# Norms that multiply x by its gain first, two late modulation slabs, and an early split of four merged chunks

### What is the reference?

```python
def _rmsnorm(x, g):
    return x * rsqrt(mean(x * x, axis=-1) + EPS) * g

def _layer(x, cond, ...):
    mod = silu(cond) @ w_mod + b_mod
    sh1, sc1, g1, sh2, sc2, g2 = split(mod, 6)
    h = _rmsnorm(x, g_mix) * (1 + sc1) + sh1
    ... = split(h @ w_in)                   # attention, conv, window, pool, gates
    x = x + g1 * (sum_k(gates_k * (br_k @ w_br_k)) @ w_o)   # the sum over k is "merged"
    h2 = _rmsnorm(x, g_ffn) * (1 + sc2) + sh2
    a, b = split(h2 @ w_gu)
    x = x + g2 * ((silu(a) * b) @ w_down)
```

### What was edited?

The gain `g * (1 + scale)` of a whole norm is computed at once and earlier; ScalarE multiplies each chunk of x by it into `xg` right after it has squared the chunk. In the second norm of each layer, and in the norm between the layers, VectorE then multiplies `xg` by the broadcast factor in place, ScalarE adds the shift for the high part, and VectorE adds the shift and subtracts the high part. The first norm of layer 0 keeps its form. Unit 3 of a layer is split within the norm ahead of the layer. VectorE's dot products are 36 instead of 34 and sit one unit earlier; the late slabs are two instead of three, one asked for at `down` unit 6 and the other at unit 12. Chunks 0 to 3 of `merged` are split at units 8 to 11 of the last branch. The loop over the last two branches is written out on TensorE, ScalarE and VectorE.

```diff
-DOTS = 34
+DOTS = 36
+TAIL = (48 - 8 - DOTS) // 2
@@ plan
+    for d in range(4):
+        hooks[AC + 8 + d].append(("merged", d))
-    hooks[F + 3].append(("cond_next", 0))
+    hooks[F + 1].append(("cond_next", 0))
     for x in range(2):
-        hooks[F + 3].append(("load_next", x))
+        hooks[F + 1].append(("load_next", x))
-    for x in range(4):
-        hooks[F + 5 + 2 * x].append(("dot_next", x))
-        hooks[F + 5 + 2 * x].append(("load_next", x + 2))
-    for x in range(16, 20):
-        hooks[F + 5 + 2 * x].append(("dot_next", x))
+    for x in [0, 1, 2, 3, 16, 17, 18, 19]:
+        hooks[F + 4 + 2 * x].append(("dot_next", x))
         hooks[F + 5 + 2 * x].append(("load_next", x + 2))
     for x in range(20, DOTS):
-        at = base["down"] + 1 + 2 * (x - 20)
+        at = base["down"] + 2 * (x - 20)
         hooks[at].append(("dot_next", x))
         if x + 2 < DOTS:
-            hooks[at].append(("load_next", x + 2))
-    hooks[base["down"] + 4] += [("load_tail_next", x) for x in range(3)]
+            hooks[at + 1].append(("load_next", x + 2))
+    for x in range(TAIL):
+        hooks[base["down"] + 6 + 6 * x].append(("load_tail_next", x))
@@ TensorE, ScalarE, VectorE
-                with pe.Fori(0, 2) as it:
+                for it in range(2):
@@ TensorE, between the layers
                     tail(0)
+                    statistics(l + 1, 0)
                     tail(1)
-                    statistics(l + 1, 0)
-                    tail(2)
                     broadcast(l + 1, 0)
@@ ScalarE
+            def merged_chunk(l, d):
+                act.wait_ge(*merge_done(l, 16 + d))
+                act.mul(br_hi[:, d, :], merged[:, d, :], 0.5).then_inc(merged_hi.sem, 1)
@@ ScalarE, square, behind the activation
+                if k < 8:
+                    if k == 0:
+                        act.wait_ge(*gain_ready(l, 4))
+                    gained(l, k, 1)
+                else:
+                    with act.If(l < DEPTH - 1):
+                        if k == 8:
+                            act.wait_ge(*gain_ready(l + 1, 3))
+                        gained(l, k, 0)
+            def gained(l, k, which):
+                for c, part in enumerate((LAT, CTX)):
+                    ins = act.mul(xg[:, k % 8, part], x[:, k % 8, part], gain[:, which, k % 8, c:c + 1])
+                ins.then_inc(x_gained.sem, 1)
@@ ScalarE
+            def renorm(l, which):
+                shift = (M_SH1, M_SH2)[which]
+                for d in range(DC):
+                    act.wait_ge(*x_normed(l, 8 * which + d))
+                    for c, part in enumerate((LAT, CTX)):
+                        ins = act.activation(h_hi[:, d, part], xg[:, d, part], ACT.Identity, bias=modc[:, shift + d, c:c + 1])
+                    ins.then_inc(h_hi_ready.sem, 1)
+                    if which == 0 and d == 4:
+                        split(l, LOOKAHEAD)
@@ ScalarE and VectorE, slot
-                else:
+                elif n:
                     split(l, n + LOOKAHEAD, it, per)
@@ ScalarE, behind the branches
-                for d in range(DC):
-                    act.wait_ge(*merge_done(l, 16 + d))
-                    act.mul(br_hi[:, d, :], merged[:, d, :], 0.5).then_inc(merged_hi.sem, 1)
+                for d in range(4, DC):
+                    merged_chunk(l, d)
@@ VectorE
+            def merged_chunk(l, d):
+                dve.wait_ge(*merged_hi(l, d))
+                lo_part(br_lo[:, d, :], merged[:, d, :], br_hi[:, d, :], 0.5).then_inc(merged_split.sem, 1)
+            def renorm(l, which):
+                shift = (M_SH1, M_SH2)[which]
+                def low(d):
+                    dve.wait_ge(*h_hi_ready(l, 8 * which + d))
+                    for c, part in enumerate((LAT, CTX)):
+                        ins = dve.scalar_tensor_tensor(h_lo[:, d, part], xg[:, d, part], modc[:, shift + d, c:c + 1],
+                                                       h_hi[:, d, part].bitcast(F32), ALU.add, ALU.subtract)
+                    ins.then_inc(h_ready.sem, 1)
+                for d in range(DC + 1):
+                    if d == 0:
+                        dve.wait_ge(*x_bcast(l, which))
+                    if d < DC:
+                        dve.wait_ge(*(x_gained(l, d) if which else x_gained(l - 1, 8 + d)))
+                        dve.tensor_tensor(xg[:, d, :], xg[:, d, :], tr[:, 0, 0:T], ALU.mult).then_inc(x_normed.sem, 1)
+                    if d:
+                        low(d - 1)
@@ VectorE, between the layers
                     mean_square(l + 1, 0)
                     vectors(l + 1, (l + 1) % DEPTH)
-                    norm(l + 1, 0)
-                    for j in range(3):
+                    renorm(l + 1, 0)
+                    split(l + 1, LOOKAHEAD)
+                    for j in range(TAIL):
```

More of the change, by code:

```diff
@@ L353, in program @@
         h_lo = place("h_lo", [P, DC, T], F32R)
-        tail_h1 = place("tail_h1", [P, SLAB], at=place.end - DC * T * 4)
+        xg = place("xg", [P, DC, T], at=place.end - DC * T * 4)
         G = top
@@ L539, in program @@
         start_ready = signal("start_ready", 0)
-        tail_ready = signal("tail_ready", 3, before=3)
+        tail_ready = signal("tail_ready", TAIL, before=TAIL)
+        x_gained = signal("x_gained", 16)
         mod_added = signal("mod_added", 0)
@@ L603, in load_vector @@
                     .then_inc(vectors_in.sem, 16)
-        tail_bank = [sc[:, 0, :], sc[:, 1, :], tr[:, 1, :]]
-        tail_slab = [tail_h0[:, :], tail_h1[:, :], tail_w[:, :]]
-        tail_row = [next_row[:, 0, :], next_row[:, 1, :], mod_row[:, 0, :]]
+        tail_bank = [sc[:, 0, :], sc[:, 1, :]]
+        tail_slab = [tail_h0[:, :], tail_w[:, :]]
+        tail_row = [next_row[:, 0, :], next_row[:, 1, :]]
         start_bank = [bank[:, 3, :], tr[:, 1, :], sc[:, 0, :], sc[:, 1, :]]
@@ L1168, in hook @@
                 elif what == "load_tail_next":
-                    act.wait_ge(*(ff_split(l, FC - 1) if i == 2 else unit_done(l, N_D - 1)))
+                    act.wait_ge(*(ff_split(l, FC - 1) if i else unit_done(l, N_D - 1)))
                     load_mod(act, tail_slab[i], (l + 1) % DEPTH, slice(DOTS // 2 + i, DOTS // 2 + i + 1),
                              tail_in[i].sem)
+                elif what == "merged":
+                    if it:
+                        merged_chunk(l, i)
                 elif what == "kout":
@@ L1278, in _ @@
                     slot(l, n)
-                with act.Fori(0, 2) as it:
+                for it in range(2):
                     for n in range(N_AC, N_AC + 16):
                         slot(l, n, it, 16)
-                for d in range(DC):
-                    act.wait_ge(*merge_done(l, 16 + d))
-                    act.mul(br_hi[:, d, :], merged[:, d, :], 0.5).then_inc(merged_hi.sem, 1)
+                for d in range(4, DC):
+                    merged_chunk(l, d)
                 for n in range(N_O, N_F):
@@ L1290, in _ @@
                     act.copy(late_row[j], late_bank[j][:, 0:2 * P]).then_inc(late_row_ready.sem, 1)
-                norm(l, 1)
+                renorm(l, 1)
                 for n in range(N_F, N_F + 4):
@@ L1576, in low @@
                     lo_part(h_lo[:, d, :], nf[:, d % 4, :], h_hi[:, d, :]).then_inc(h_ready.sem, 1)
-                if which:
-                    dve.wait_ge(*mod_ready(0, 11))
-                    gains(0, DC, tail_ready(l, -1), 4)
                 for d in range(DC + 1):
@@ L1595, in norm, with all_gains @@
                         whole(d)
+            def all_gains(l, which, vectors_of):
+                sc_, g_ = (M_SC1, M_SC2)[which], (V_GMIX, V_GFFN)[which]
+                dve.scalar_tensor_tensor(gain[:, which, :, :], modc[:, sc_:sc_ + DC, :], 1.0,
+                                         vectors_of[:, g_:g_ + DC].unsqueeze(2).broadcast_to([P, DC, 2]),
+                                         ALU.add, ALU.mult).then_inc(gain_ready.sem, 1 if which else 4)
+            def renorm(l, which):
[14 more added lines that the diff above has]
+                        low(d - 1)
             def slot(l, n, it=0, per=0):
@@ L1617, in _ @@
             dve.nop().then_inc(dot_ready.sem, 1)
-            dve.nop().then_inc(tail_ready.sem, 3)
+            dve.nop().then_inc(tail_ready.sem, TAIL)
             for k in range(DC):
@@ L1662, in _ @@
             norm(0, 0, start)
+            split(0, LOOKAHEAD)
             dve.wait_ge(*loaded_all(0, 0))
@@ L1668, in _ @@
                     slot(l, n)
-                with dve.Fori(0, 2) as it:
-                    chain.enter("branches", it)
+                for it in range(2):
                     for n in range(N_AC, N_AC + 16):
                         slot(l, n, it, 16)
[L1673 to L1676, removed]
+                for d in range(4, DC):
+                    merged_chunk(l, d)
+                dve.wait_ge(*mod_ready(0, 11))
+                dve.wait_ge(*tail_ready(l, -1))
+                all_gains(l, 1, vec)
```

(9 more changed lines are left out.)

### Where does the old version spend its time?

How to read it: one execution, slowest core, us unless ns; L and a number is a source line. 1 busy time by engine, 2 the same in 40 slices (tenths; PEclk the granted TensorE clock), 3 DMA queues, 4 the chain that set the end, 5 groups by cost and what they waited for, 6 DMA issues and landing times.

```text
span 1480.3 us, 26134 instructions
## 1 busy us (share of the span) xinstructions
PE 1436.4 (97%) x9053; PEld 1375.6 (93%) x9053; DVE 871.2 (59%) x1609; ACT 589.1 (40%) x1082; POOL 177.6 (12%) x173
## 2 busy tenths in 40 slices
PE   5999999999999999998998999999999999999998
PEld 4899999998988999998988999999999989999998
DVE  4776666543444777776776866655453674445333
ACT  3544454532333433332244454544433453333222
POOL 2220020111222000000012211101131300000000
PEclk7999999999999999999999999999999999999999
DMA  9532123256665555547653232232344724332341
GB/s 350 181 122 86 58 86 114 87 182 203 220 217 202 186 183 172 188 159 256 220 173 126 98 96 72 77 127 87 100 139 131 256 87 141 128 127 93 112 130 52
DMA packets 68364, 215.58 MB, mean 146 GB/s; under 512 B 7896, under 2 KB 9240, under 8 KB 68120
## 3 DMA queue, kind: packets, MB, share of 16 engines
q1 hardware_dynamic: 55736, 168.50, 34.2%
q10 hardware_dynamic: 12096, 44.57, 8.8%
q0 software_dynamic: 416, 1.05, 0.2%
HBM read 211.98 MB, written 2.11 MB: 145 GB/s over the span
## 4 chain that ended last, share of the span: by engine, by line
PE 85%; DVE 6%; issue 5%; ACT 2%; ACTq 1%; DMA 1%; POOL 0%; DVEq 0%; POOLq 0%
PE bank L763 26%; PE bank L765 25%; PE bank L764 25%; DVE unread L1426 2%; PE tr L932 2%; PE sc L908 2%; PE tr L917 2%; ACT w_hi L1078 1%; DVE w_lo L1320 1%; PE sc L834 1%; PE tr L864 1%; DMA mod_w<-in_w_mod_pack 1%; ACTq L663 0%; DMA tok<-in_x_prompt 0%; DVE nx L1564 0%
## 5 line engine op out<-in xcount | busy, mean ns | idle before, releaser
L763 PE MATMUL bank<-h_hi,w_lo 128*128 128x384 f32 x1664 | 569.0, 342 | 11.3 <-DVE h_lo L1325 6.9
L765 PE MATMUL bank<-h_hi,w_hi 128*128 128x384 f32 x1664 | 558.6, 336 | 0.0
L764 PE MATMUL bank<-h_lo,w_hi 128*128 128x384 f32 x1664 | 558.2, 335 | 0.0
L1320 DVE TENSOR_TENSOR w_lo<-raw,w_hi 128x1024 fp32r<-128x1024 f32 (+3 forms) x352 | 385.3, 1098 | 289.8 <-ACT w_hi L1078 289.6
L1078 ACT CAST w_hi<-raw 128x1024 fp32r<-128x1024 f32 (+3 forms) x352 | 322.4, 922 | 126.7 <-PE bank L765 108.3
L763 PEld LDWEIGHTS bank<-h_hi,w_lo 128*128 128x128 f32 x1664 | 313.9, 189 | 23.9 <-issue 12.5
L764 PEld LDWEIGHTS bank<-h_lo,w_hi 128*128 128x128 f32 x1664 | 314.3, 189 | 0.0
L765 PEld LDWEIGHTS bank<-h_hi,w_hi 128*128 128x128 f32 x1664 | 313.7, 188 | 0.0
L763 PE MATMUL bank<-br_hi,w_lo 128*128 128x384 f32 (+1 forms) x384 | 132.0, 344 | 3.3 <-DVE br_lo L1326 3.3
L765 PE MATMUL bank<-br_hi,w_hi 128*128 128x384 f32 (+1 forms) x384 | 128.6, 335 | 0.0
L764 PE MATMUL bank<-br_lo,w_hi 128*128 128x384 f32 (+1 forms) x384 | 128.5, 335 | 0.0
(11 more groups left out here) (191 smaller groups left out, 1290.4 us busy)
## 6 DMA issues: line engine op xcount, KB each, us to landing
raw<-in_w_pack SPq DMA_DIRECT2D x224, 512.0 KB, 4.5
mod_t<-in_w_mod_t ACTq DMA_DIRECT2D x34, 512.0 KB, 3.4
raw<-in_w_pack SPq DMA_DIRECT2D x64, 256.0 KB, 3.2
mod_w<-in_w_mod_pack ACTq DMA_DIRECT2D x32, 512.0 KB, 5.1
raw<-in_w_pack SPq DMA_DIRECT2D x32, 384.0 KB, 3.8
raw<-in_w_pack SPq DMA_DIRECT2D x32, 320.0 KB, 3.5
start_w<-in_w_mod_pack SPq DMA_DIRECT2D x12, 512.0 KB, 12.6
late_w<-in_w_mod_pack ACTq DMA_DIRECT2D x8, 512.0 KB, 11.6
```

The costliest lines, as they stand in the source:

```text
L763: pe.matmul(out, w[1], r[0], start=start, stop=False)
L764: pe.matmul(out, w[0], r[1], start=False, stop=False)
L765: return pe.matmul(out, w[0], r[0], start=False, stop=stop)
L1320: dve.tensor_tensor(to, src, hi.bitcast(F32), ALU.subtract).then_inc(lo_ready.sem, 1)
```

### What were the times without the change?

| what | before |
|---|---|
| time, median of 3 runs | 1480.38 us (1479.11 to 1481.85) |
| the profiled execution, its own time | 1481.95 us |
| its span | 1480.3 us |
| granted TensorE clock, mean | 0.993 |
| TensorE busy | 1436.4 us, 97% |
| weight loads of TensorE busy | 1375.6 us, 93% |
| VectorE busy | 871.2 us, 59% |
| ScalarE busy | 589.1 us, 40% |
| GpSimd busy | 177.6 us, 12% |
| chain that ended last | PE 85%, DVE 6%, issue 5%, ACT 2% |

### What was expected?

The prediction took TensorE, busy 97% of the span, to bound the kernel, so only its waits could be won. Its terms summed to about -7 us, giving 1473.5 us, between 1466 and 1479.5.

### Faster or slower?

New time over old: 0.9941, so faster.

The changed kernel took 1473.61 us (median of 5 runs, 1471.55 to 1474.78) against 1481.85 us before (5 runs, 1479.11 to 1482.31), a ratio of 0.9941 with a 95% interval of 0.9930 to 0.9953. The profiled execution took 1471.98 us, its span 1470.3 us, 10.0 us less than before.

A forecast was written before the change was run, and what follows sets the result against it.

The forecast's parts named there:

- Dots one unit earlier: Feed-forward and `down`: of 6.7 us of other weight waits, where dots move by one unit, -1 us, very uncertain.
- The stretch from the late slabs to the norm: Between the layers: the last dot at `down` unit 30 costs +1.5 us, one late slab less gives -0.5 us.
- a last dot that delays the last residual: At `down` unit 30, between the last two residuals: two VectorE passes delay the last residual and the statistics, +1.5 us.
- one slab less: Between the layers: one late slab less is worth -0.5 us.
- The split of merged chunks: At the merged products: splitting merged chunks 0 to 3 early takes both TensorE waits away, -3.3 us.
- Unit 3 split within the norm: Between the layers: unit 3's slab is ready long before; TensorE's own loop turn may remain, so -2.5 of 3.8 us.
- The norm's pace between the layers: Shorter VectorE work in the norm, whose pace was just behind TensorE's: about -1 us; nothing in the second norm.
- The strongest way to the other side: In every `down` group: shifted dots delay residuals and weight splits, adding some 10 us of waits, giving 1483 us.

### Why the prediction came out right, though its terms did not

The prediction gave 1473.5 us, 7 us below the 1480.38 us that three runs of the kernel before had shown; 1473.61 us was measured, 8.2 us below the 1481.85 us of five runs. That the sum came so close is luck: its largest terms erred both ways. The main cause of the gain was the one term that it priced at 1 us and called very uncertain: VectorE's dot products now lie one unit ahead of the ScalarE request that waits for them. Moved alone, in the kernel before, they took the time from 1482.83 to 1472.96 us, a ratio of 0.9939, as much as the whole change (0.9941). With the request moved along, back into the dot's own unit, the kernel took 1484.49 us; about a third of what the feed-forward and `down` lost by that (11.2 us) is the hold-up by the dot alone, the rest goes with one wait of 4.72 us where the moved request met the six requests for the late slabs, and with the half clock behind it.

The mechanism: ScalarE's work in the traces keeps the order of its program. Its request for the next chunk, which needs the buffer that the dot reads, waited for the dot's end, and the rounding of the next weights stood behind it; VectorE's low part came later still, and TensorE ran out of split weights seven times in the feed-forward and `down` of layer 0. The Trainium skill, page "Trainium Architecture — The Big Picture", section "What this means for kernel authors", says that the engines are independent and that work on one does not block work on another unless a semaphore is put between them; the trace agrees, the tie here being the request's wait, behind which ScalarE of the kernel before stood idle 4.38 us ahead of the rounding at 692.90, until the dot had ended.

Point by point:

- **Dots one unit earlier, -1 us.** This is the step that failed. It took the waits for `w_lo` that the view of waits lists there (6.7 us) and counted 1 of them, without a reason for the 1 and without a word of ScalarE's request that waits for the dot. Measured: the stretch from the second norm to the late slabs went from 283.73 to 274.76 us, -9.0. On the weight loads ahead of those products the same seven waits came to 8.9 us, which is nearly all of it. The change also spread the requests for the late slabs; alone that was worth 2.4 us of this stretch, but with the dots moved it adds nothing, 274.76 against 274.85 us.
- **The stretch from the late slabs to the norm, +1.0 us** (a last dot that delays the last residual, +1.5, and one slab less, -0.5). The mechanism was right and the size was off: the stretch went from 7.51 to 12.13 us, +4.6. The last dot's two passes took 2.04 and 1.23 us ahead of the last residual, and TensorE waited 3.32 us for the last square. Then the granted clock, which had been 1.00 through this place, stood at 0.50 from 756.8 to 759.5 and at 0.62 from there to 764.5, and the 16 products of the slab behind the statistics took 1.93 us instead of 1.07. With the last dot moved one unit earlier the wait was 1.85 us and the stretch 8.90 us; the other 1.4 us were not traced to a part of the change.
- **The split of merged chunks, -3.3 us.** Measured -1.9: the two waits of 1.67 us became 1.03 and 0.43. The chunks were ready; behind them stood the low part of the third `out` unit's weights, which VectorE ended at 435.95, after 1.85 us where it mostly takes 1.22.
- **Unit 3 split within the norm, -2.5 of 3.8 us.** Measured -0.9: the wait of 3.82 us became one of 2.91 us with no recorded releaser. That TensorE's own turn of the loop may hide behind the old wait was foreseen, but not that it nearly fills it; that the 2.91 us are the turn of the loop is inferred, not shown.
- **The norm's pace between the layers, -1 us.** Right: the stretch to unit 3 without its final wait went from 13.96 (17.78 less 3.82) to 12.75 us (15.66 less 2.91), -1.2. In the second norm nothing was gained (41.61 and 41.58 us from the first merged product to the norm's first), as forecast.
- **The strongest way to the other side**, that the shifted dots add some 10 us of waits in `down`, did not come: the stretch that holds them became 9.0 us shorter. With the requests moved along with the dots the time did go up, but by 1.7 us over the kernel before (1484.49 against 1482.83 us).

These terms add up to -8.4 us; the span fell by 10.0, and the last 1.5 or so lie ahead of the merged products of layer 0, in the start's loads and a wait for a modulation slab (0.81 us before, none after), which is gone with the dots moved alone as well and shows up again, with 0.4 to 1.1 us, in the three other runs. Since the dots alone give the whole gain, the rest of the change, the new norm form, the two slabs, the early splits and the loop written out, gives nothing that can be measured: the 4 us that it wins at the joints are about what it loses between the layers.

### What carries over to other kernels?

Ask of each request for a transfer on a computing engine what it waits for, and what of that engine's own work stands behind it: put the request one step after the work that frees its buffer, and not beside it, and keep other requests out of the place right behind one that waits. Where an engine's records show two like jobs done at once behind a long idle, look for the wait in front of the first. And when a sum comes out right, check the terms stretch by stretch before trusting them for the next change.

### What did the runs show of the hardware that was not expected?

The granted clock of TensorE made one saving at the joint worth less than the wait that it removed: with the last dot moved one unit earlier the stretch from the first late slab to the norm's first product fell by 3.2 us, and 2.8 us came back behind it. In the kernel before the clock stayed at 1.00 through the joint, with TensorE busy 5.59 of 7.50 us; in the changed kernel TensorE was busy 1.09 of 4.40 us and then had 0.50 for the next 2.70 us, the lower of its two levels (1.2 instead of 2.4 GHz). With the last dot moved it was busy 2.55 of 4.40 us, and the half clock came later, 0.50 from 759.5 to 764.5, where the large products begin at 762.76 and the first took 0.69 us instead of 0.44. The Trainium skill, page "TensorE: Matmul & The Clock Gate", section "What's actually happening", describes a gate that halves the clock when TensorE has been idle and gives it back when it is busy; the trace agrees in kind.

VectorE passes with two inputs were slower at times: the last dot 2.04 us against 1.22, the third `out` unit's low part 1.85 against 1.22. GpSimd was adding when both began (its adds ran from 751.47 to 752.69 and from 432.06 to 434.86):

```profile
751.47 1.22 POOL L1799 TENSOR_TENSOR x_acc<-x_acc,x_sq 128x384 f32<-128x384 f32 x1 [16.82 <-ACT x_sq L1144]
```

The changed kernel's trace lists 15 single VectorE passes of this shape (128x1024) that took over 1.4 us; each of them began during a GpSimd add and ended 1.07 to 1.09 us after that add had ended. This looks as if VectorE's pass got going only when GpSimd's add was done; no run changed the one to see the other.
